# A hybrid attention and FFN block: merges stretched to the next one's start, two importance buffers, a new order of the first chunks' steps, and down weights cast in DRAM

### What does this kernel compute?

```python
def hybrid_mixer(u, ...):
    ...
    y_a = differential_attention(dq, dk, dv, lam)
    y_a = rms_norm(y_a, diff_subln_g) * (1.0 - lam_init)
    y_a = y_a.reshape(B, S, A_WIDTH) @ w_branch_a
    ...
    o_c, o_s, o_w = nsa_attention(nq, k_cmp, v_cmp, k_sel, kv(vs_), k_win, kv(vw_))
    y_b = g[:, :, 0] * o_c + g[:, :, 1] * o_s + g[:, :, 2] * o_w
    y_b = y_b.reshape(B, S, B_WIDTH) @ w_branch_b
    return (mg[:, :, 0] * y_a + mg[:, :, 1] * y_b) @ w_out

# nsa_attention, for each query block
    o_c = jnp.einsum('bqghc,bcgd->bqghd', pc.astype(vc.dtype), vc)      # compressed keys
    imp = jnp.einsum('bqgc,cn->bqgn', pc.sum(axis=3), overlap)           # importance of the blocks
    _, idx = lax.top_k(imp, topk)                                        # 16 of 64 blocks
    o_s = ...                                                            # attention over the chosen blocks
    o_w = ...                                                            # sliding window of 512

# the layer
    h = h + hybrid_mixer(rms_norm(h, attn_norm_g), ...)
    h = h + (jax.nn.silu(u @ w_gate) * (u @ w_up)) @ w_down              # u = rms_norm(h, ffn_norm_g)
    return rms_norm(h, final_norm_g)
```

### Which lines change?

Five things are changed.

- A merge's window of slots ends one slot after `yb1` of the next group (the slot of its last transposes of y_b), where it ended four slots after the next group's last selected step; its atoms are spread by a weight (a transposes atom counts 6, the others 2). The output projection waits for the mixed tiles two at a time, as it reads them.
- The importance tile `imp` has two buffers, so a chunk's initial copy waits for the block choice of the chunk before the last.
- In the first two chunks the compressed steps are spread among the window steps (one, then three or two window steps, and so on), and the first chunk's chains go round four banks (4 to 7), where they went round three.
- The down weights are cast from float32 to bf16 by eleven DRAM to DRAM transfers, 25 slots apart, from the start of chunk 3 on. The eleven casting loads from DRAM to SBUF (six in the tail, five in the FFN's first pass, on GpSimd's queue) become eleven bf16 loads on SyncE's queue, all in the FFN's first pass (J from 4 to 14).
- A scratch tensor in DRAM holds the cast down weights.

```diff
--- before.py
+++ after.py
@@ -1073,7 +1073,13 @@
             for st in lst:
                 for g in sorted(set(p[0] for p in st["pieces"])):
                     left[(C, br, st["j"], g)] = left.get((C, br, st["j"], g), 0) + 1
-    B = Lane([st for C in range(NG) for st in parts[C][0] + parts[C][1]], lambda C, i: 5 + i % 3 if C < 2 else 5)
+    by_j = []
+    for C, gap in ((0, 3), (1, 2)):
+        cmp_, win = parts[C][0], parts[C][1]
+        for j in range(4):
+            by_j += [cmp_[j]] + (win[gap * j:gap * j + gap] if j < 3 else win[3 * gap:])
+    B = Lane(by_j + [st for C in range(2, NG) for st in parts[C][0] + parts[C][1]],
+             lambda C, i: 4 + i % 4 if C == 0 else 5 + i % 3 if C == 1 else 5)
     A = Lane([st for C in range(NG) for st in parts[C][2]], lambda C, i: 4 + i % 2 if C == NG - 1 else 4)
     info = {C: {} for C in range(NG)}
     slots = []
@@ -1236,7 +1242,7 @@
     done = {}
     for G in range(NG):
         if G + 1 < NG:
-            a, b = info[G]["yb1"] - 1, info[G + 1]["end"] + 4
+            a, b = info[G]["yb1"] - 1, info[G + 1]["yb1"] + 1
             if G == 0:
                 a = max(a, info[1]["wslot"] + 2)
         else:
@@ -1254,10 +1260,11 @@
                 atoms.append(("t", G, qs - 2, 0, 0, 1))
         w = b - 8 - a
         low = a
+        size = [6 if at[0] == "t" else 2 for at in atoms]
         for x, at in enumerate(atoms):
             if at[0] == "y" and at[3] == 1:
                 low = info[G]["yb1"] + 2
-            n = max(a + x * w // len(atoms), low)
+            n = max(a + sum(size[:x]) * w // sum(size), low)
             if at[0] == "o":
                 info[G].setdefault("mo", n)
             pe.setdefault(n, []).append(at)
@@ -1282,7 +1289,7 @@
     pbuf = [cv.t(BF16, 1024) for _ in range(NPB)]
     acc = [cv.t(F32, 4, 512) for _ in range(2)]
     ca = Carver(c.angs[:].bitcast(BF16), 4096)
-    imp = ca.t(F32, 4, 2, 64)
+    imp = [ca.t(F32, 4, 2, 64)]
     selb = ca.t(BF16, 4, 2, 64)
     selbT = ca.t(BF16, 512)
     imp2 = cv.t(F32, 64)
@@ -1306,6 +1313,7 @@
     junk = cv.t(BF16, D)
     hT = [cv.t(BF16, 8, 128) for _ in range(2)]
     ss = [cv.t(F32, 4) for _ in range(4)]
+    imp.append(cv.t(F32, 4, 2, 64))
     wo_ld = sem("mwo_ld")
     wm_ld = [sem("mwm_ld0"), sem("mwm_ld1")]
     g_ld = sem("mg_ld")
@@ -1351,7 +1359,7 @@
     ns_all = ns + VLAG + 4
     selq_at = {max(info[C]["selT"] + 2, info[C]["lastwin"] + 1): C for C in range(NG)}
     wo_at = [info[1]["selw"] + 4 + 4 * i for i in range(4)]
-    wd_at = [info["tail"] + 2 + 4 * i for i in range(6)]
+    wd_at = [info[3]["first"] + 25 * i for i in range(11)]
     c.mhTc_v, c.mh_st, c.mhT_st = hTc_v, h_st, hT_st
 
     def mask_aps(P, m):
@@ -1381,17 +1389,13 @@
                 h.wait_ge(qk_pe, info[1]["e_win"])
                 h.dma_start(out=Wo[:, 2 * q:2 * q + 2, :], in_=c.wout_d[:, 2 * q:2 * q + 2, :]).then_inc(wo_ld, 16)
             if n in wd_at:
-                if n == wd_at[0]:
-                    h.wait_ge(pv_pe, len(chains))
-                h.wait_ge(gt_pe, 16 * (NG - 1) + 2 * wd_at.index(n))
-                c.load_wd(h, wd_at.index(n))
+                c.cast_wd(h, wd_at.index(n))
             for C in range(NG):
                 if n == info[C]["first"]:
-                    if C:
-                        wait_pos(h, top_v, 32 * C)
+                    wait_pos(h, top_v, 32 * (C - 1))
                     h.wait_ge(btab_ld[C % 2], 16 * (C // 2 + 1))
                     for g in range(2):
-                        h.tensor_copy(out=imp[:, :, g, :], in_=btab[C % 2]).then_inc(imp0_p, 1)
+                        h.tensor_copy(out=imp[C % 2][:, :, g, :], in_=btab[C % 2]).then_inc(imp0_p, 1)
                 if n == info[C]["win"] and 1 <= C and C + 1 < NG:
                     h.wait_ge(qk_pe, info[C - 1]["e_cmp"])
                     load_cmk(h, C + 1)
@@ -1408,7 +1412,7 @@
                     if ch["ncmp"] % 8 == 0:
                         h.wait_ge(imp0_p, 2 * (C + 1))
                     wait_pos(h, imp_p, ch["ncmp"])
-                    h.tensor_tensor(out=imp[:, :, g, 1:64], in0=imp[:, :, g, 1:64], in1=tmi[ch["ncmp"] % 2][:, :, 1:64], op=ALU.add).then_inc(imp_p, 1)
+                    h.tensor_tensor(out=imp[C % 2][:, :, g, 1:64], in0=imp[C % 2][:, :, g, 1:64], in1=tmi[ch["ncmp"] % 2][:, :, 1:64], op=ALU.add).then_inc(imp_p, 1)
                 else:
                     h.wait_ge(rd_v, ch["k"] + 1)
                     wait_pos(h, add_p, ch["nadd"])
@@ -1612,12 +1616,14 @@
                             if y == 0:
                                 wait_pos(h, wo_ld, 64)
                                 h.wait_ge(tan_a, 16 * (G + 1))
-                                h.wait_ge(mix_v, 8 * (G + 1))
-                            h.wait_ge(mul_v, 16 * (G + 1))
+                            else:
+                                h.wait_ge(mul_v, 16 * (G + 1))
                         else:
                             h.wait_ge(ho_v, 2 * t - 1 + y)
                             if x == 3 and y == 0:
                                 h.wait_ge(hTc_v, 4 * G + 1)
+                    if x == 0 and y == 0:
+                        h.wait_ge(mix_v, 8 * G + 2 * q + 2)
                     for dc in (2 * q, 2 * q + 1):
                         ins = h.matmul(bk(6 + y), mT[:, dc, x * 128:(x + 1) * 128], Wo[:, dc, y * 512:(y + 1) * 512], start=dc == 0, stop=dc == 7,
                                        skip_group_check=True)
@@ -1723,7 +1729,7 @@
             if n in unit_at:
                 C, i = unit_at[n]
                 qs, g = divmod(i, 2)
-                iv = imp[:, qs, g, :]
+                iv = imp[C % 2][:, qs, g, :]
                 v0 = 32 * C + 4 * i
                 if i == 0:
                     h.wait_ge(imp_p, 8 * (C + 1))
@@ -1796,8 +1802,15 @@
     fin_v = sem("ffin_v")
     y_st = [sem(f"fy_st{i}") for i in range(3)]
 
+    wdc_ld = sem("fwdc_ld")
+
+    def cast_wd(h, q):
+        h.dma_start(out=c.wd_s[q], in_=c.wd_d[:, 2 * q:2 * q + 2, :]).then_inc(wdc_ld, 16)
+
     def load_wd(h, q):
-        h.dma_start(out=Wd[:, 2 * q:2 * q + 2, :], in_=c.wd_d[:, 2 * q:2 * q + 2, :]).then_inc(wd_ld, 16)
+        if q == 0:
+            h.wait_ge(wdc_ld, 11 * 16)
+        h.dma_start(out=Wd[:, 2 * q:2 * q + 2, :], in_=c.wd_s[q]).then_inc(wd_ld, 16)
 
     def load_wr(h, J):
         h.dma_start(out=wr[J % 4], in_=c.wgu_s[J % 22]).then_inc(wr_ld[J % 4], 16)
@@ -1809,12 +1822,9 @@
             load_wr(h, J)
         h.dma_start(out=gfin, in_=c.fin_g_d.partition_broadcast(128)).then_inc(gf_ld, 16)
 
-    c.load_wd, c.ffn_first_loads = load_wd, first_loads
+    c.cast_wd, c.load_wd, c.ffn_first_loads = cast_wd, load_wd, first_loads
 
     def gpsimd(h):
-        for q in range(6, 11):
-            h.wait_ge(gu_pe, 1 + 3 * (q - 6))
-            load_wd(h, q)
         for t in range(NT):
             b = t % 2
             h.wait_ge(sq_v, t + 1)
@@ -1833,6 +1843,8 @@
                 if J >= 4:
                     h.wait_ge(gu_pe, J - 3)
                     load_wr(h, J)
+                if J < 15 and J >= 4:
+                    load_wd(h, J - 4)
                 if j == 4 and G + 1 < NG:
                     wait_pos(h, gu_pe, 22 * G)
                     h.dma_start(out=hT[(G + 1) % 2], in_=c.hTn_s[G + 1]).then_inc(hT_ld[(G + 1) % 2], 16)
@@ -1951,6 +1963,7 @@
     c.h_s = scr("h_s", [SEQ, D], F32)
     c.hTn_s = scr("hTn_s", [NG, 128, 4, 8, 128], BF16)
     c.wm_s = scr("wm_s", [8, 128, 24, 128], BF16)
+    c.wd_s = scr("wd_s", [11, 128, 2, D], BF16)
     c.wgu_s = scr("wgu_s", [22, 128, 2, 8, 128], BF16)
 
     with ExitStack() as st:
```

### Where does the old version spend its time?

The page is one execution under the profiler, slowest core; times in us unless marked ns, Lnnn a source line. Parts: engine busy times, 40 slices in busy tenths (PEclk is TensorE's granted clock), DMA queues, the critical chain, the costliest instruction groups (busy, mean ns, idle before and its releaser), DMA issues.

```text
span 3024.2 us, 62732 instructions; the slowest of 8 cores (3011.9 to 3024.2 us)
## 1 busy us (share of the span) xinstructions
PE 2769.5 (92%) x23267; PEld 1547.2 (51%) x23526; DVE 1355.7 (45%) x3547; ACT 1647.3 (54%) x2130; POOL 630.2 (21%) x986
## 2 busy tenths in 40 slices
PE   6998899989996889899999999978999999999997
PEld 3556666666554445555555555533444444444443
DVE  6664444545976676555553443223222222222222
ACT  4649999997664656678787889941110110110110
POOL 5651111112223443332322222011000000000000
PEclk9999999999998899999999999989999999999998
DMA  7426334132213342323232222255543343443441
GB/s 178 141 76 84 73 72 69 23 66 55 79 62 93 73 143 83 136 103 103 102 94 85 88 81 85 92 171 164 160 175 131 140 169 132 145 166 134 147 146 64
DMA packets 93750, 331.15 MB, mean 110 GB/s; under 512 B 16305, under 2 KB 26802, under 8 KB 87986
## 3 DMA queue, kind: packets, MB, share of 16 engines
q1 hardware_dynamic: 80098, 271.19, 26.0%
q0 software_dynamic: 13360, 55.94, 9.6%
HBM read 307.53 MB, written 76.55 MB: 127 GB/s over the span
## 4 chain that ended last, share of the span: by engine, by line
PE 72%; ACT 10%; DVE 8%; issue 8%; DMA 2%; POOL 0%; DVEq 0%; ACTq 0%; POOLq 0%; SPq 0%
PE pair L1858 20%; PE pair L1870 10%; ACT arena L579 7%; PE pair L1595 6%; PE pair L1555 6%; PE pair L1577 5%; PE pair L458 5%; PE pair L844 5%; PE pair L1605 3%; PE pair L1622 3%; PE pair L520 2%; ACT arena L1658 2%; PE pair L488 2%; PE pair L1550 2%; DMA arena<-wm_s 1%
## 5 line engine op out<-in xcount | busy, mean ns | idle before, releaser
L1658 ACT ACTIVATE arena<-pair 128x1024 bf16<-128x1024 f32 (+2 forms) x744 | 735.5, 1008 | 236.2 <-PE pair L1555 109.9
L1858 PE MATMUL pair<-arena 128*128 128x512 bf16 x2816 | 610.0, 379 | 0.0
L1877 ACT ACTIVATE arena<-pair 128x512 f32<-128x512 f32 x176 | 105.1, 597 | 767.8 <-PE pair L1858 767.8
L579 ACT ACTIVATE arena<-pair 128x1024 bf16<-128x1024 f32 (+1 forms) x544 | 489.4, 1110 | 16.7 <-PE pair L488 16.5
L1858 PEld LDWEIGHTS pair<-arena 128*128 128x128 bf16 x2816 | 275.8, 98 | 332.7 <-issue 1.1
L1577 PEld LDWEIGHTS pair<-arena 128*128 128x128 bf16 x5808 | 280.0, 99 | 188.6 <-issue 71.4
L1577 PE MATMUL pair<-arena 128*128 128x65 bf16 (+1 forms) x5808 | 313.4, 198 | 43.9 <-DVE arena L1691 25.1
L1555 PE MATMUL pair<-arena 128*128 128x512 bf16 (+3 forms) x1103 | 311.8, 366 | 21.9 <-ACT arena L1658 16.8
L1892 DVE TENSOR_TENSOR arena<-arena,pair 128x512 bf16<-128x512 f32 x176 | 121.0, 687 | 465.4 <-ACT arena L1877 465.4
L1870 PE MATMUL pair<-arena 128*128 128x512 bf16 x1376 | 302.2, 379 | 1.7
L520 PE MATMUL pair<-arena 128*128 128x129 bf16 x4224 | 292.9, 221 | 10.3 <-DVE arena L670 5.0
(11 more groups left out here) (179 smaller groups left out, 3059.5 us busy)
## 6 DMA issues: line engine op xcount, KB each, us to landing
arena<-wgu_s SPq DMA_DIRECT2D x176, 512.0 KB, 4.2
arena<-wm_s SPq DMA_DIRECT2D x64, 768.0 KB, 4.3
arena<-x SPq DMA_DIRECT2D x64, 512.0 KB, 5.1
arena<-xTn_s SPq DMA_DIRECT2D x16, 1024.0 KB, 5.5
h_s<-arena SPq DMA_DIRECT2D x32, 512.0 KB, 2.8
arena<-h_s SPq DMA_DIRECT2D x32, 512.0 KB, 5.1
y<-arena POOLq DMA_DIRECT2D x32, 512.0 KB, 3.3
wgu_s<-w_gu POOLq DMA_DIRECT2D x22, 512.0 KB, 6.5
```

Of the source, the lines that this page charges most:

```text
L579: h.activation(out=pbuf[n % NP].rearrange("p (s q) -> p s q", s=2)[:, :, 0:w], in_=src.rearrange("p (s q) -> p s q", s=2)[:, :, 0:w], func ...
L1658: h.activation(out=dst, in_=src, func=AF.Exp, scale=0.125)._wait_ge(qk_pe, s["e"] + 1).then_inc(ex_a, 1)
L1858: ins = h.matmul(bk(4 + 2 * (j % 2) + i), wr[J % 4][:, i, k, :], hT[G % 2][:, :, k, :], start=k == 0, stop=k == 7, skip_group_check=True)
```

### What were the times without the change?

| | before |
|---|---|
| time, median of 3 runs (lowest to highest) | 3026.79 us (3023.05 to 3382.1) |
| time of the profiled execution, its span | 3025.76 us, 3024.2 us |
| TensorE matmuls busy | 2769.5 us, 92% |
| VectorE busy | 1355.7 us, 45% |
| ScalarE busy | 1647.3 us, 54% |
| GpSimd busy | 630.2 us, 21% |
| mean granted TensorE clock, slowest core | 0.978 |
| chain that ended last, share of TensorE | 72% |

### Did it help?

New time over old: 0.9892, so faster.

The changed kernel ran its undisturbed timed executions in 2992.24 and 2993.94 us, beside 3023.05 to 3026.79 us before: a ratio of 0.9892, 95% interval 0.9875 to 0.9909, or 33 us less (28 to 38).

What follows compares the result with a forecast made beforehand. The prediction took TensorE to set the end nearly everywhere, with gains only where it idles or runs at a low clock. Its terms, 8 + 10 + 11 - 1 = 28 us, gave 2998 us, range 2974 to 3022.

Steps and rivals of the forecast that it cites:

- three places: Start of the sparse stage, middle and tail, where TensorE idles or runs at a low clock: 8, 10 and 11 us gained.
- the tail's mechanism: Tail: merge weights' loads share the DMA engines with the FFN's first loads and the down weights' cast, which goes away.
- The opening: Start of the sparse stage: spreading compressed steps among window steps over four banks removes some PV waits for readouts, 8 us.
- The middle: Seven groups: filled slots between merges, evenly spread transposes and the freed importance wait gain 1.5 us a group, 10 us.
- The tail: Tail: 9 us from TensorE's 17.7 us wait for merge weights, and 2 us for a better clock.
- The term of 9 us for the wait: Tail: TensorE's 17.7 us wait for merge weights shrinks as the cast leaves, FFN loads staying queued ahead; 9 us gained.
- the clock's: Tail: a better granted clock, 0.87 there before, gains 2 us.
- The FFN's first pass: FFN's first pass: 1 MB per 3.5 us step, 300 GB/s, a thin margin; 0 to 3 us lost, 1 in the sum.
- the strongest objection: Later block choice leaves VectorE-bound opening, 15 us; crowded first pass adds 10; tail stays held by FFN loads: 3045 us.

### Why was the prediction right, and where it was not?

The forecast was 2998 us, by 28 us of gain in three places; the kernel came to 2993, by 33. That the time was so close is in part luck: the tail's mechanism held, but the opening's gain came from another edit than it was given, and the middle's from an edit that was no term of the sum.

**The main cause.** About half of the gain, 17 of 33 us with the merge's part of the change made alone, comes from the merge, and within it most from its least visible edit: the first output projection tile waits for the mixed tiles two at a time, as it reads them. By itself this took 11 us off the kernel (ratio 0.9965). TensorE had stood 10.5 us in all, once at each of the seven projections' starts, for VectorE's last mix; it no longer does. With the new window and weights but the old wait, the kernel was 4 us slower than before, and adding the finer wait brought it to 17 us faster. Another 12 us (ratio 0.9959 for that part alone) come from taking the down weights' cast out of the tail, and 4 us from the second importance buffer. The three ratios, 0.9959, 0.9945 and 0.9988, multiply to 0.9892, the ratio measured for the whole change; each has an interval of 0.001 to 0.002 either way, so a match to the last digit is chance.

**The opening: 8 us forecast, 5 measured, and most of it from another edit.** The prediction gave this gain to the new order of steps and the four banks, which were to remove waits of the PV matmuls for VectorE's readouts. That step failed. On the mean of the cores these waits were 12.4 us in the opening before, 14.5 with the second importance buffer alone and 13.9 with the new order added. VectorE had as much to do in any order: it was busy for 79 us before (of 922 to 1026 us) and for 78 in the changed kernel (922 to 1022). What gained was the second importance buffer: alone it shortened the opening by 3.3 us. GpSimd used to stand 9.7 us at chunk 1's table until the block choice of chunk 0 was done, and a mask for which TensorE waited 6.5 us came behind it in GpSimd's work. The prediction had put this buffer into the middle's sum. With the new order added, the opening was another 1.7 us shorter and the stretches behind it 1.2 longer, and the kernel took 3022 us, the same as without it.

**The middle: 10 us forecast, 13.6 measured.** The forecast was that filled slots let TensorE stand less, 1.5 us a merge, with the even spread and the buffer. That step failed as to its mechanism. With the window alone the wait for exp did fall, from 14.6 us to 7.0, but TensorE's whole idle time in the seven merges stayed, 63.6 us against 62.6, as waits for VectorE, ScalarE and GpSimd inside and beside the merge rose by as much. The merges still took 7.0 us less, of which 3.3 are less time at half clock and the rest isn't explained. The finer wait was no term of the sum, though made alone it gave 12.2 us here and took 9 us of idle time away, which is all that the changed kernel has less of it (53.5 us against 62.6). The spread by weight was counted as a gain and costs 6 us (947.5 us for the seven merges without the weights, 953.5 with them). 7.0 + 12.2 - 6.0 makes 13.2 us, so the forecast's 10 came near by an omission and an error of opposite sign. The idle time that the forecast started from was also too high, 9.4 of 100 us at 1600 us on a core some of whose records are missing, where a core with all of them had 8.0.

**The tail: 11 us forecast, 14.1 measured.** The mechanism held: the merge weights' loads shared the DMA engines with the casting loads, and with these gone TensorE's wait for them went from 17.7 us to 8.7 on the slowest cores, from 19.1 to 8.6 on the mean of the eight. What is left of the wait has the FFN's first loads before it, which SyncE still issues ahead of all but one of the merge weights' loads, as forecast; whether they cause it was not tested by moving them. The term of 9 us for the wait was measured at 9.0, or 10.5 on the mean; the clock's was too small: 2 us forecast, but the time at half clock fell from 22.2 to 12.5 us, which is 4.8 us of work. The parts made alone do not add up: without the cast the tail was 12.5 us shorter, and with the new merge plan alone it was 2.2 longer, yet with both it is 14.1 shorter. The plan alone had raised the wait for the merge weights from 19.1 to 22.9 us, and with the casts gone that increase is gone too. When the six loads were put back in the tail as bf16, half of the tail's gain was lost (83.4 us, between 76.3 and 90.4), so moving the bytes is worth 7 us, and dropping the cast, which reads twice the bytes, 7 to 9. The Trainium skill, page "DMA: Bandwidth & Descriptors", section "Queues, rings and completion order", says that each DMA engine serves the queues it has work for in turn, packet by packet; by that rule a load on GpSimd's queue takes turns with SyncE's merge weights, and the trace agrees as far as it shows them slowed: their loads landed in a median of 8.5 us with the casts beside them, 6.7 us with the bf16 loads, 5.8 us with neither.

**The FFN's first pass: 1 us of loss forecast, none measured.** The pass now loads 1 MB a step, and the prediction scaled its ceiling to 300 GB/s from a stretch that had casting loads in it. The windows of the changed kernel show how close it was (columns: us, busy by engine, clock, DMA share, GB/s):

```profile
2057.00:2135.00 78.00, 78.00 (x357) 35.13 (x356) 14.45 (x21) 14.83 (x23) 0.00 (x0) 0.98 0.70 236
2066.00:2100.00 34.00, 34.00 (x159) 15.45 (x158) 6.88 (x10) 5.94 (x10) 0.00 (x0) 1.00 0.99 335
```

For 34 us the DMA engines are 99% busy at 335 GB/s, and TensorE does not wait once. The margin was thin as forecast, but the rate reached lies above the 300 GB/s taken.

**The casts' new place: no cost seen.** With the down weights' part of the change made alone, eleven DRAM to DRAM casts during chunks 3 and on, the seven merges changed by 0.4 us; TensorE did not wait for a DMA there.

**What the strongest objection said.** The prediction's way to be slower was that the later block choice leaves only VectorE-bound work in the opening, 15 us. It did not come about: with the new order and the second buffer the opening took 103.1 us, with the buffer alone 104.8. The FFN loads did stay ahead of the merge weights, as that case had it, but the wait halved all the same. (Its two costs, 15 and 10 us on 3027, would have made 3052 us, or 3042 with the middle's gain kept, and not the 3045 given.)

### What carries over to other kernels?

Before stretching or reweighting a background task that fills an engine's slots, look at the waits inside it: a matmul group that contracts over eight tiles need not wait for all eight before its first matmul, and removing one such wait a merge gave more here (11 us) than filling the slots between merges (7 us in the merges, and no idle time less). Where one wait falls, add up the engine's whole idle time before calling it gained: here the wait for exp halved and others took its place. Price every wait that a diff moves, however small its line, and count what the stop does to the clock beside the stop itself. Work that is not needed soon, a cast above all, should be kept out of the stretch where another load is on the critical path, and put where the DMA engines are half idle.

### What did the runs show of the hardware?

The granted clock made a large part of several differences. A stop of TensorE of 1.6 us on average, once a merge, went with 16.3 us more at half clock over the seven merges (33.4 against 17.1 us), 8.2 us of work beside 11.5 us of waiting. How the low clock follows from such stops isn't shown: between the fourth merge's start and the fifth's the changed kernel had 9.4 us at half clock on the mean of its cores, the kernel before 4.3, and that stretch became 2.8 us longer (146.3 against 143.5 us). Which gap sets this off was not isolated.
